# Scaling the shifted norms one tile ahead, and turning the rows of h between the router's products

**Profiler page.** The page is one execution under the profiler, slowest core; times in us unless marked ns, Lnnn a source line. Parts: engine busy times, 40 slices in busy tenths (PEclk is TensorE's granted clock), DMA queues, the critical chain, the costliest instruction groups (busy, mean ns, idle before and its releaser), DMA issues. The chain is left out here.

```text
span 3054.2 us, 33059 instructions
## 1 busy us (share of the span) xinstructions
PE 2795.3 (92%) x12937; PEld 2266.7 (74%) x12937; DVE 1627.2 (53%) x2388; ACT 719.6 (24%) x1301; POOL 773.3 (25%) x797
## 2 busy tenths in 40 slices
PE   6999979989969999999999789899999899867995
PEld 5888867767758888888888589788888677655663
DVE  4343557867743444465455446555455443455766
ACT  2101124444421100111011145321010243322323
POOL 1111111111102211121112168521111133223543
PEclk9999989989969999999999889999999797868997
DMA  4434322212213333344344400044344350039996
GB/s 132 146 110 145 117 69 56 59 53 62 56 32 93 98 97 98 98 121 145 112 146 125 132 1 2 15 131 145 112 146 113 51 63 21 21 112 325 379 372 237
DMA packets 491364, 347.23 MB, mean 114 GB/s; under 512 B 34429, under 2 KB 463306, under 8 KB 490954
## 3 DMA queue, kind: packets, MB, share of 16 engines
q1 hardware_dynamic: 451840, 270.05, 30.9%
q10 hardware_dynamic: 37066, 66.68, 6.3%
q0 software_dynamic: 2304, 8.39, 0.7%
HBM read 314.66 MB, written 30.41 MB: 113 GB/s over the span
## 5 line engine op out<-in xcount | busy, mean ns | idle before, releaser
L225 POOL TENSOR_SCALAR w_hi<-w_lo_exact 128x1024 fp32r<-128x1024 f32 x369 | 409.6, 1110 | 1883.2 <-DMA w_lo_exact<-in_ffn_w_gate 405.6
L240 PE MATMUL bank<-h_hi,w_hi 128*128 128x512 f32 x1992 | 797.9, 401 | 34.0 <-DVE h_lo L311 18.1
L241 PE MATMUL bank<-h_lo,w_hi 128*128 128x512 f32 x1992 | 784.9, 394 | 0.0
L242 PE MATMUL bank<-h_hi,w_lo 128*128 128x512 f32 x1992 | 784.5, 394 | 0.0
L232 DVE TENSOR_TENSOR w_lo<-w_lo_exact,w_hi 128x1024 fp32r<-128x1024 f32 x369 | 451.1, 1224 | 119.2 <-POOL w_hi L225 118.1
L240 PEld LDWEIGHTS bank<-h_hi,w_hi 128*128 128x128 f32 x1992 | 380.3, 191 | 129.0 <-ACT h_hi L320 16.0
L242 PEld LDWEIGHTS bank<-h_hi,w_lo 128*128 128x128 f32 x1992 | 379.6, 191 | 81.1
L241 PEld LDWEIGHTS bank<-h_lo,w_hi 128*128 128x128 f32 x1992 | 380.5, 191 | 79.8 <-issue 2.6
L240 PE MATMUL bank<-g_hi,w_hi 128*128 128x512 f32 x704 | 273.9, 389 | 0.0
L241 PE MATMUL bank<-g_lo,w_hi 128*128 128x512 f32 x704 | 273.9, 389 | 0.0
L242 PE MATMUL bank<-g_hi,w_lo 128*128 128x512 f32 x704 | 273.9, 389 | 0.0
(11 more groups left out here) (451 smaller groups left out, 3820.0 us busy)
## 6 DMA issues: line engine op xcount, KB each, us to landing
w_lo_exact<-in_ffn_w_gate SPq DMA_DIRECT2D x88, 512.0 KB, 3.7
w_lo_exact<-in_ffn_w_up SPq DMA_DIRECT2D x88, 512.0 KB, 3.9
w_lo_exact<-in_ssm_w_in SPq DMA_DIRECT2D x48, 512.0 KB, 3.8
mod_w<-in_w_mod ACTq DMA_DIRECT2D x48, 512.0 KB, 3.7
e_lo_exact<-in_w_gate SPq DMA_DIRECT2D x92, 256.0 KB, 6.9
e_lo_exact<-in_w_up SPq DMA_DIRECT2D x92, 256.0 KB, 8.3
e_lo_exact<-in_w_down SPq DMA_DIRECT2D x46, 512.0 KB, 9.8
w_lo_exact<-in_ffn_w_down SPq DMA_DIRECT2D x32, 512.0 KB, 3.7
```

The costliest lines, as they stand in the source:

```text
L225: ge.tensor_scalar(k.w_hi[:, u % SLOTS, :], k.raw[:, u % SLOTS, :], 1.0, 0.0, ALU.mult, ALU.add).then_inc(*k.up("w hi", u))
L240: te.matmul(k.bank[bank][:, :], hi, x_hi, start=first, stop=False)
L241: te.matmul(k.bank[bank][:, :], hi, x_lo, start=False, stop=False)
L242: return te.matmul(k.bank[bank][:, :], lo, x_hi, start=False, stop=stop)
```

**Old kernel.**

- time before, median of 3: 3057.31 us (3053.62 to 3057.76)
- the profiled execution's own time: 3055.58 us
- its span: 3054.2 us
- PE (TensorE matmuls) busy: 2795.3 us, 92%
- PEld (weight loads) busy: 2266.7 us, 74%
- DVE (VectorE) busy: 1627.2 us, 53%
- ACT (ScalarE) busy: 719.6 us, 24%
- POOL (GpSimd) busy: 773.3 us, 25%

**Reference program.**

```python
def modulate(h, shift, scale):
    return h * (1.0 + scale[:, None, :]) + shift[:, None, :]

def second_block(x, c, ...):
    ...
    h = modulate(rms_norm_2(x, norm_mix[l]), shift_m, scale_m)
    x = x + gate_m[:, None, :] * hybrid_mixer(h, ...)
    h = modulate(rms_norm_2(x, norm_ffn[l]), shift_f, scale_f)
    x = x + gate_f[:, None, :] * hierarchical_moe(h, ...)
    return rms_norm_2(x, norm_final)

def hierarchical_moe(h, w_rg, b_rg, w_re, b_re, w_gate, w_up, w_down):
    group_logits = (jnp.einsum('bsd,dg->bsg', h, w_rg) + b_rg).astype(F32)
    ...  # the best of 4 groups
    expert_logits = (jnp.einsum('bsd,de->bse', h, w_re) + b_re).astype(F32)
    ...  # the best 2 of the 4 experts of that group, and their weights
    for e in range(N_EXPERTS):
        hidden = jax.nn.silu(h @ w_gate[e]) * (h @ w_up[e])
        y = y + combine[..., e:e + 1] * (hidden @ w_down[e])
    return y
```

**Change tried.** In both shifted norms VectorE scales tile n before it takes the low part of tile n - 1. In the experts' stage TensorE turns the four blocks of a tile right behind the router's three matmuls on that tile, into eight bank halves of which bank 3 is used twice; ScalarE's copies of the first half lie between its `h hi` of tiles 5 to 7, the rest behind them; the logits are turned after all of that, in bank 4. The three small loads that ScalarE issues come before its norm.

```diff
 def norm_vector(k, stage, scale, shift):
     ve = k.ve
     ve.wait_ge(*k.at("inverse rms", stage))
-    for n in range(KD):
-        t = norm_slot(k, n)
-        if n >= 4:
-            ve.wait_ge(*k.at("h hi", (stage, n - 4)))
-            ve.wait_ge(*k.last("h lo"))
-        ve.scalar_tensor_tensor(t, k.x[:, n, :], scale(n), k.nr[:, :], ALU.mult, ALU.mult).then_inc(*k.up("scaled", (stage, n)))
-        ve.wait_ge(*k.at("h hi", (stage, n)))
-        ve.scalar_tensor_tensor(k.h_lo[:, n, :], t, shift(n), k.h_hi[:, n, :].bitcast(F32), ALU.add, ALU.subtract).then_inc(*k.up("h lo", (stage, n)))
-
-
-def norm_scalar(k, stage, shift):
+    for n in range(KD + 1):
+        if n < KD:
+            if n >= 4:
+                ve.wait_ge(*k.at("h hi", (stage, n - 4)))
+                ve.wait_ge(*k.at("h lo", (stage, n - 4)))
+            ve.scalar_tensor_tensor(norm_slot(k, n), k.x[:, n, :], scale(n), k.nr[:, :], ALU.mult, ALU.mult).then_inc(*k.up("scaled", (stage, n)))
+        if n:
+            ve.wait_ge(*k.at("h hi", (stage, n - 1)))
+            ve.scalar_tensor_tensor(k.h_lo[:, n - 1, :], norm_slot(k, n - 1), shift(n - 1), k.h_hi[:, n - 1, :].bitcast(F32), ALU.add,
+                                    ALU.subtract).then_inc(*k.up("h lo", (stage, n - 1)))
+
+
+def norm_scalar(k, stage, shift, between=None):
     ae = k.ae
     exp_tables(k)
     inverse_rms_scalar(k, stage, D, 7)
     for n in range(KD):
+        if between:
+            between(n)
         ae.wait_ge(*k.at("scaled", (stage, n)))
         ae.activation(k.h_hi[:, n, :], norm_slot(k, n), ACT.Identity, bias=shift(n)).then_inc(*k.up("h hi", (stage, n)))
...
+NATURAL_BANKS = (3, 4, 5, 6), (1, 2, 7, 3)
...
 def moe_tensor(k):
     te, u0 = k.te, k.unit_at["moe"]
     norm_tensor(k, "moe")
-    first_units(k, "moe", (u0,), (0,))
-    for n in range(2 * NT):
-        if n == 2:
-            te.wait_ge(*k.at("logits", "moe"))
-            for tt in range(NT):
-                ins = te.transpose(k.bank[2][:, tt * NL:(tt + 1) * NL], k.logits_t[:, span(tt)], k.ident[0:NL, 0:NL])
-            ins.then_inc(*k.up("turned", "logits"))
-        if n >= 4:
-            te.wait_ge(*k.at("h natural", n - 4))
-        for m in range(n % 2 * 4, n % 2 * 4 + 4):
-            out = k.bank[3 + n % 4][:, span(m % 4)]
-            te.matmul(out, k.h_hi[:, m, span(n // 2)], k.ident_r[:, :], start=True, stop=False)
-            ins = te.matmul(out, k.h_lo[:, m, span(n // 2)], k.ident_r[:, :], start=False, stop=True)
-        ins.then_inc(*k.up("h turned", n))
+    te.wait_ge(*k.at("split", u0))
+    for m in range(KD):
+        te.wait_ge(*k.at("h hi", ("moe", m)))
+        te.wait_ge(*k.at("h lo", ("moe", m)))
+        ins = block(k, u0, m, 0, k.h(m), m == 0, m == KD - 1)
+        if m == KD - 1:
+            ins.then_inc(*k.up("unit", u0))
+        half = m // 4
+        for tt in range(NT):
+            if m == 4 and tt == NT - 1:
+                te.wait_ge(*k.at("h natural", (0, 0)))
+            out = k.bank[NATURAL_BANKS[half][tt]][:, span(m % 4)]
+            te.matmul(out, k.h_hi[:, m, span(tt)], k.ident_r[:, :], start=True, stop=False)
+            ins = te.matmul(out, k.h_lo[:, m, span(tt)], k.ident_r[:, :], start=False, stop=True)
+            if m % 4 == 3:
+                ins.then_inc(*k.up("h turned", (tt, half)))
+    te.wait_ge(*k.at("logits", "moe"))
+    te.wait_ge(*k.at("h natural", (1, 0)))
+    for tt in range(NT):
+        ins = te.transpose(k.bank[4][:, tt * NL:(tt + 1) * NL], k.logits_t[:, span(tt)], k.ident[0:NL, 0:NL])
+    ins.then_inc(*k.up("turned", "logits"))
     te.wait_ge(*k.at("route", "both"))
+    te.wait_ge(*k.at("h natural", (2, 1)))
     bank = k.bank[SPARE_BANK]
...
 def moe_scalar(k):
     ae, d = k.ae, k.d
-    norm_scalar(k, "moe", lambda n: k.mod[:, 24 + n:25 + n])
     ae.wait_ge(*k.at("x", ("mixer", KD - 1)))
...
-    for n in range(2 * NT):
-        ae.wait_ge(*k.at("h turned", n))
-        ae.copy(k.h_rows[:, n // 2, n % 2 * T:(n % 2 + 1) * T], k.bank[3 + n % 4][:, :]).then_inc(*k.up("h natural", n))
+    norm_scalar(k, "moe", lambda n: k.mod[:, 24 + n:25 + n], lambda n: moe_natural_scalar(k, n - 5, 0) if n >= 5 else None)
+    moe_natural_scalar(k, NT - 1, 0)
+    for tt in range(NT):
+        moe_natural_scalar(k, tt, 1)
...
+def moe_natural_scalar(k, tt, half):
+    k.ae.wait_ge(*k.at("h turned", (tt, half)))
+    k.ae.copy(k.h_rows[:, tt, half * T:(half + 1) * T], k.bank[NATURAL_BANKS[half][tt]][:, :]).then_inc(*k.up("h natural", (tt, half)))
```

More of the change, by code:

```diff
@@ L2377, in moe_pool @@
     ge.wait_ge(*k.at("zeroed", "all"))
-    ge.wait_ge(*k.at("h natural", 2 * NT - 1))
+    ge.wait_ge(*k.at("h natural", (NT - 1, 1)))
     for n in range(2 * NT):
@@ L2481, in moe_tensor @@
     ins.then_inc(*k.up("ranked", 0))
-    te.wait_ge(*k.at("h natural", 2 * NT - 1))
+    te.wait_ge(*k.at("h natural", (NT - 1, 1)))
     moe_turn_rows_tensor(k, 0)
@@ L2729, in moe_vector @@
     ve.wait_ge(*k.at("turned", "logits"))
-    ve.tensor_copy(k.lg[:, :, :], k.bank[2][:, 0:NT * NL].rearrange("p (a b) -> p a b", a=NT)).then_inc(*k.up("route", "logits"))
+    ve.tensor_copy(k.lg[:, :, :], k.bank[4][:, 0:NT * NL].rearrange("p (a b) -> p a b", a=NT)).then_inc(*k.up("route", "logits"))
     ve.wait_ge(*k.last("route"))
```

**Outcome.** New time over old: 0.9953, so close to no change.

With the change the kernel takes 3042.25 us (median of 6, 3035.7 to 3044.88), against 3055.86 us of the kernel before beside it: ratio 0.9953, interval 0.9938 to 0.9967. The forecast was 3046.5 us, 3040 to 3052.

What follows compares the result with a forecast made beforehand. Both norms were taken as bound by a loop through VectorE and ScalarE. Router's net gain near 5 us (cold) or 11 us (warm) plus the mixer's 4 us made 9 or 15 us; predicted 3046.5 us, range 3040 to 3052.

Steps and rivals of the forecast that it cites:

- the term of the mixer: Mixer's norm: from 2.40 us a tile to TensorE's pace of about 1.5 us in its last four or five tiles, 4 us.
- that of the router's stage: Router's stage: net gain near 5 us at half clock, near 11 us if the clock rises to 2.4 GHz midway.
- The tail behind the router's products: From the router's last product to the scatter: 14.0 instead of 20.8 us with the turning taken out, 6.8 us less.
- The step that failed: Router's stage: moving the turning between the products saves 6.8 us behind the last product, which itself comes about 2 us later.
- The two cases of the clock: TensorE in the router's stage: half clock throughout, or 2.4 GHz from midway; 9 or 15 us gained at the end.
- The cold one: TensorE at half clock among the router's products: last product about 2 us later, net gain near 5 us there.
- The warm one: Denser mix lifts TensorE to 2.4 GHz midway: last product about 4 us earlier, gain near 11 us; nearly even odds.
- The pace of 3.0 us a tile: Router's products with turning between: at half clock three products 0.43 us apart and eight turns of 0.21 us, 3.0 us on TensorE.
- The slow case of the prediction: Half-clock TensorE waits 1 us per low part, last product 9 us later, mixer's 4 us lost: near 3059 us; slower 0.03.
- all of it reaches the end: Experts' later stream starts earlier as a whole, so all gains reach the kernel's end: 9 us cold, 15 us warm.

**Why the prediction was right in direction and size, and which steps missed.**

The forecast was 3046.5 us, about 11 us less than before. The kernel took 3042.25 us beside 3055.86 in one comparison and 3038.78 beside 3054.45 in another, ratios 0.9953 and 0.9947; the second time lies 1.2 us under the range of 3040 to 3052. That the total came so near is in part luck: the term of the mixer was too small by about half, and that of the router's stage was reached by another way than the one described.

Two stretches of the trace are compared below. The mixer stage runs from the start of the norm's sum on TensorE ahead of the mixer to that ahead of the experts, the router stage from there to the first scatter; the logits are taken up by VectorE just behind the router's last product. Stages come from one traced execution of each kernel, times from the median of several.

**The main cause is the new order on VectorE in the two norms.** With only that, the rows still being turned behind the router's products, the kernel took 3035.75 us against 3054.88, ratio 0.9944 (0.9928 to 0.9960): as much as the whole change. The mixer's norm alone gave 0.9971, the router's norm alone 0.9959. With only the turning moved and the old order kept it was 3046.52 us, ratio 0.9970.

**The tail behind the router's products was right.** The prediction said that with the turning taken out of it, the time from the last product to the scatter falls from 20.8 to 14.0 us. It measured 13.75 and 12.88 us in two traces of the change, and 13.76 us with the turning moved alone (ratio 0.9970).

**Its credit was not.** The step that failed put the router stage's gain down to the move of the turning and gave the router's norm nothing of its own. With the router's norm ahead and the turning in its old place, the tail fell to 12.50 us, and the stage from 46.36 to 35.85 us; the whole change had 41.23 and 36.24 us. With the norm ahead TensorE had no gaps in its last three tiles; the granted clock went from 0.50 to 1.00 there, and the dense turning behind them ran at 0.11 us a matmul instead of 0.21, nearly hidden by the route's work on VectorE. The prediction took half clock for a property of the turning in its old place: it was at 0.50 in the two traces with the old order there (nothing changed, and the mixer's norm alone ahead) and at 1.00 in the two with the new one. That the closed gaps are what raised the clock is argued from these four traces, not isolated. The gains of the two parts don't add up: 19.1 us for both norms ahead and 8.4 us for the move alone, against 13.6 and 15.7 us for the whole. With both norms already ahead, nothing measured shows that the move of the turning brings more; the router stage was 0.8 and 5.8 us longer with it.

**The two cases of the clock both came.** The cold one (last product 2 us later, gain of the router stage 5 us) is the first trace of the change: logits 1.9 us later than before, stage 5.1 us shorter. The warm one (4 us earlier, gain 11 us) is near the second: 2.2 us earlier, stage 10.1 us shorter, as the tail too was 1.1 us shorter than the 14.0 forecast. The way there was another one: the prediction had the clock low from the start and perhaps rising midway, while in both traces it rose to 1.00 in the second tile, and in the first it fell back to 0.50 ahead of the fifth. The Trainium skill, TensorE: Matmul & The Clock Gate, in What's actually happening, says that the number of matmuls at the low clock changes from run to run of one kernel, with the phase of the clock's control; these two traces agree, 0.50 and 1.00 at the same tiles.

**The pace of 3.0 us a tile was right, and its reason was only half of it.** The prediction blamed TensorE at half clock. In the first trace of the change TensorE stood at full clock for tiles 2 and 3 and still got a tile every 3.0 us (tiles counted from 0): VectorE's two operations each kept a beat of 1.50 us with one of GpSimd's splits of the experts' weights (1.05 us, then 0.46 us of idle time), against 0.66 us without them. In the whole change with the splits started only behind the norm, the logits came 20.56 us behind the norm's sum instead of 27.48 and 23.36, and the kernel took 3033.02 us, ratio 0.9930; the loads of the weights ran on at 353 GB/s beside that norm, so it wasn't they that held VectorE. The slow case of the prediction, 1 us of waiting for each low part on top of half clock, came in part only: the waits were 1.1 to 1.2 us a tile, but at full clock. The Trainium skill, SBUF — State Buffer, Who interferes with whom, states that a VectorE instruction with two SBUF inputs contends with a GpSimd instruction that reads SBUF; the run without the splits agrees, with 0.66 us an operation instead of 1.50.

**The mixer's term was mis-sized.** The prediction gave it 4 us, the room down to TensorE's pace in the last tiles. The stage took 298.0 to 301.6 us in the five traces with this norm ahead and 307.2 to 311.5 us in the three without, 8.6 us between the means. What waits there is not only TensorE. ScalarE issues its DMAs and then copies a result for the convolution behind its part of the norm, and TensorE waits for that copy. The last low part came 7.4 us earlier (14.7 us behind the norm's sum instead of 22.0), the first such copy 7.2 us earlier (26.8 instead of 34.0), and TensorE's wait for it shrank as well. TensorE's first matmul behind this wait, before and then after, with the wait in brackets:

```profile
2422.86 0.79 PE L240 MATMUL bank<-h_hi,w_hi 128*128 128x512 f32 x1 [4.60 <-ACT xb L1990]
```

```profile
2411.88 0.50 PE L240 MATMUL bank<-h_hi,w_hi 128*128 128x512 f32 x1 [2.77 <-ACT xb L1994]
```

That is 34.6 and 27.4 us behind the norm's sum. On average over the five and the three traces the lead was 5.3 us at the last matmul ahead of this wait, 7.6 us at the first behind it, and 9.1 us another 47 matmuls on, 39 instead of 48 us behind the sum. So all of the 8.6 us is won at the start of the stage: the norm's own waits gave somewhat more than the forecast, and the shorter wait for ScalarE's copy and, behind it, fewer matmuls at half clock added the rest. Further on, in the attention, single traces gain or lose some 2 to 3 us more.

**That all of it reaches the end held within the spread.** The experts' stage, from the first scatter to the end, took 312.4 us before and 310.5 to 316.8 us in the seven traces with some part of the change, 312.2 and 316.8 us with the whole of it. The 4.4 us that the first trace of the change seems to give back there are of the size of this spread.

**What to carry to other kernels.**

A loop through two engines is worth opening by one tile even where a third engine seems to set the pace: VectorE's 7.4 us in the mixer's norm came through at the stage's end, as ScalarE's next work stood behind it and TensorE waited for that. Before moving work out of a tail, ask at which clock it runs there and what the engine did just ahead of it: where the gaps in front of the turning had closed, it took half the time in its old place. And two improvements that shorten the same wait may not add up; try each alone and one without the other.

**What the runs showed of the hardware that I had not expected.**

In these traces the turning ran at the clock that TensorE had when it came to it. The same 64 matmuls with the identity, 128 columns and a weight load each, stayed at 1.2 GHz for 14.3 us without a gap when they followed tiles with gaps, and ran at 2.4 GHz when they followed three tiles without gaps (two traces of each). VectorE and GpSimd kept a strict beat: 1.50 us for one VectorE operation and one split, where VectorE's operation alone took 0.66 us.
